# Query halves and pieces of three projection tiles between the pairs of index scores, which use three PSUM pairs

## The chip, the cores and the metric

The kernel runs on one core of one Trainium2 chip. The metric is the device time of one execution in microseconds (us); lower is better. PE is TensorE (matmuls), ACT is ScalarE, DVE is VectorE, POOL is GpSimd, and SP is the engine that starts most of the transfers. Each engine works off its own list of instructions in order, and waits on semaphores that the others raise. `arena` in the rows is the one large SBUF buffer in which nearly all working arrays lie. PSUM has eight banks of 128 x 512 float32; the kernel names them `bank[0]` to `bank[7]`, and two neighbours together `pp[0]` to `pp[3]`.

## What is computed

One decoder block in float32 for 1024 tokens of width 1024. What matters here are the first projections and the choice of keys:

```python
h = rmsnorm(x, norm1_w) * (1.0 + sc1) + sh1          # sc1, sh1 from c through w_ada
proj = h @ w_in
cq, k, v, ki, wi, rq, rf, ri, rg, gates = split(proj)
cq = rmsnorm(cq, q_norm_w)
q  = cq @ w_uq                                        # queries, 8 heads of 64
qi = cq @ w_uq_idx                                    # index queries, 8 heads of 64
# per block of 128 queries, 8 index heads:
logits = einsum('qhd,sd->qhs', qi, ki) * 64**-0.5
score  = einsum('qhs,qh->qs', relu(logits), wi * 8**-0.5)
idx    = top_k(where(causal, score, -inf), 256)       # attention then sees these keys alone
# beside it, the recurrence, 4 heads of 128 channels:
f = lb + (1 - lb) * sigmoid(rf);  g = log(f);  kk = 1 - f;  qq = silu(rq);  vv = ri
rec = rmsnorm(hgrn2(qq, kk, g, vv)) * silu(rg)
# then branches, gates, w_out, and a SwiGLU feed-forward of width 2816
```

## The kernel before

The engines' lists are written out by hand; no scheduler moves anything. Each stage below is the order in which PE has it.

**Projections.** The transposed activations `hT` lie in SBUF as a rounded part and a rest (`hT_hi`, `hT_lo`), and each weight tile of `w_in` (128 columns, 512 KB) is split in the same way: SP loads it into one of two slots of a ring (`Ring`, `plan_tile`), ACT rounds it (`split_to`, L1026, `e_hi`), POOL takes the rest (`split_rests`, L844, `e_lo`). `E` numbers the tiles; even and odd ones use different buffers, so tile e can be rounded only when tile e-2 has been used. A tile of 128 channels is two halves of 512 tokens, and each half is 24 matmuls (8 pieces of the contraction by 3 products, `split_product`, L530 to L532) into `bank[0]` or `bank[1]`; ACT empties it with a sigmoid or silu (`evac`, L1013). `pj_full` and `pj_free` count halves done and halves emptied, in one order for the whole kernel, the `G_` numbers. `rf` h and `rq` h are the forget and query tiles of recurrence head h. `ri` and `rg` are made token by token in all eight banks (`token_major`).

**Index scores** (L1620 to L1632). Query blocks b = 2 to 7 (`SCORED`) are scored against their first 128(b+1) keys, two heads at a time: 24 pairs, 48 heads. The two matmuls of a pair use the upper and the lower 64 rows of the array. A head's logits go to `pp[i % 4]`; ACT takes the relu of head i into one of two buffers (L1141, `sc_relu`), when DVE has added head i-2; DVE multiplies by `wi` and adds into `W[b]` (L2048 and L2051, `sc_added`); POOL masks the diagonal when a block is complete (L856). Behind the 24 pairs come the eight halves of the attention queries (`query_half`, L1489), which ACT copies and stores to DRAM (`to_dram`), 32 small matmuls and 8 wide ones on the late parts of `w_ada` (L1710, L1714), and the tile `rq` 0.

**What follows.** PE makes `ri`, then `rf` 1 and `rq` 1 (`rfq(1)`), then `rg`, then the first four halves of gate tiles, and enters the recurrence of head 0 (`rec_first`, transposes at L1495), which needs two products of DVE (`weigh`, L2123 and L2130). DVE meanwhile searches the 256th largest score of all queries bit by bit (`search`, L2073: 24 rounds of six comparisons over `W[2]` to `W[7]`, with one scan for the recurrence, `cumulate(0)`, after the 12th). In DVE's list `weigh(0, 0)` stands behind the 24th round, and the first round stands behind the last addition of the scores. The remaining rounds lie between steps of the recurrence, where PE alternates one half of a projection tile with one level of the recurrence (`level`, L1672).

## Time and profile before

| what | value |
|---|---|
| median of three runs | 1740.16 us (1739.95, 1740.16, 1743.86) |
| span of the profiled execution | 1740.0 us |
| granted TensorE clock, mean | 0.968 |
| PE busy | 1594.2 us, 92% of the span |
| DVE busy | 1045.0 us, 60% |
| ACT busy | 713.4 us, 41% |
| POOL busy | 492.3 us, 28% |
| share of the chain that ended last | PE 80%, DVE 9%, ACT 4%, waits for nothing shown 3% |

The span runs from the first to the last instruction of the one execution that was profiled; it lies 0.2 us under the median of the runs, so spans and times can be compared directly. Busy shares are averages over stages with different limits: index scores lie at 146 to 194 us on PE, the search of the scores at 199 to 341 us on DVE, and the recurrence of head 0 starts at 369 us. The share of the chain of waits names PE for most of the program, but the answer for one stage has to be read from that stage's rows.

### The profile page before, as it was taken

To read this page: it belongs to the slowest core of one execution; us is meant where nothing else is said; L and a number is where in the kernel's file an instruction comes from. 1 tells how busy PE (TensorE), PEld (TensorE's weight loads), DVE (VectorE), ACT (ScalarE), POOL (GpSimd) and SP (SyncE) were. 2 spreads that over 40 slices of the span, in tenths; PEclk is the share of its full clock that TensorE was granted. 3 is DMA by queue.
4 is the path that set the end of the run, shared out by engine and by line. 5 is a ranking of instruction groups with operands and counts; after the bars stand their busy time and mean duration, and the time that the engine had idled before them with its cause. 6 is when DMAs were issued, how large, how long until landed. Compare 5 with 4: busy or idle time off the path is not lost.

```text
span 1740.0 us, 21047 instructions
## 1 busy us (share of the span) xinstructions
PE 1594.2 (92%) x7451; PEld 1252.3 (72%) x7451; DVE 1045.0 (60%) x1702; ACT 713.4 (41%) x1138; POOL 492.3 (28%) x371
## 2 busy tenths in 40 slices
PE   4897899999999997998999966999999999998996
PEld 2683477888888884445877745788888888887875
DVE  4677999845747487664446577555555555335345
ACT  5325523154666567564012433333333333222232
POOL 1410022243535332231000036445545543002001
PEclk8998999999999999999999978999999999999998
DMA  9562211221211221021452401232322323843441
GB/s 329 172 252 61 73 37 49 85 86 49 67 55 52 82 83 75 1 49 64 145 197 94 153 27 49 73 98 74 96 72 72 95 74 108 302 145 110 145 174 67
DMA packets 133931, 177.89 MB, mean 102 GB/s; under 512 B 9566, under 2 KB 91609, under 8 KB 133852
## 3 DMA queue, kind: packets, MB, share of 16 engines
q1 hardware_dynamic: 125210, 157.98, 28.0%
q10 hardware_dynamic: 8066, 16.78, 2.5%
q0 software_dynamic: 576, 2.10, 0.3%
q8 instruction: 47, 0.77, 0.2%
q14 instruction: 32, 0.26, 0.0%
HBM read 143.79 MB, written 32.52 MB: 101 GB/s over the span
## 4 chain that ended last, share of the span: by engine, by line
PE 80%; DVE 9%; ACT 4%; issue 3%; SPq 2%; DMA 2%; POOL 1%; DVEq 0%; ACTq 0%; POOLq 0%
PE pp L530 23%; PE pp L532 22%; PE pp L531 22%; PE pp L1672 3%; PE pp L1489 2%; DVE arena L2051 2%; PE pp L1811 2%; PE pp L1495 2%; PE pp L1781 2%; DVE cb_lo L2423 1%; DVE arena L2250 1%; SPq L648 1%; DVE h_part L2398 1%; DMA raw<-in_w_out 1%; DVE h_raw L2021 0%
## 5 line engine op out<-in xcount | busy, mean ns | idle before, releaser
L530 PE MATMUL pp<-cb_hi,wp_hi 128*128 128x512 f32 x616 | 244.9, 398 | 29.3 <-DVE cb_lo L2423 16.5
L943 POOL TENSOR_TENSOR wp_sum<-raw 128x512 f32<-128x512 f32 x110 | 146.7, 1341 | 396.1 <-PE pp L532 393.6
L532 PE MATMUL pp<-cb_hi,wp_lo 128*128 128x512 f32 x616 | 243.7, 396 | 0.0
L531 PE MATMUL pp<-cb_lo,wp_hi 128*128 128x512 f32 x616 | 243.6, 395 | 0.0
L2407 DVE TENSOR_TENSOR wp_lo<-wp_sum,wp_hi 128x512 fp32r<-128x512 f32 x110 | 92.7, 845 | 161.4 <-ACT wp_hi L1380 161.4
L844 POOL TENSOR_TENSOR e_lo<-arena,e_hi 128x1024 fp32r<-128x1024 f32 (+1 forms) x38 | 96.0, 2526 | 294.5 <-ACT e_hi L1026 294.5
L530 PE MATMUL pp<-hT_hi,e_hi 128*128 128x512 f32 x416 | 168.1, 404 | 7.5 <-POOL hT_lo L836 6.1
L2073 DVE TENSOR_SCALAR_CACHE_REDUCE arena<-arena,bound 128x384 bf16<-128x384 f32 (+2 forms) x192 | 169.4, 942 | 0.8
L532 PE MATMUL pp<-hT_hi,e_lo 128*128 128x512 f32 x416 | 164.2, 395 | 0.0
L531 PE MATMUL pp<-hT_lo,e_hi 128*128 128x512 f32 x416 | 164.2, 395 | 0.0
L530 PEld LDWEIGHTS pp<-cb_hi,wp_hi 128*128 128x128 f32 x616 | 118.3, 192 | 55.9 <-issue 31.2
L530 PE MATMUL pp<-w_hi,hid_hi 128*128 128x512 f32 x352 | 139.0, 395 | 9.8 <-issue 5.9
L1380 ACT ACTIVATE wp_hi<-wp_sum 128x512 fp32r<-128x512 f32 x110 | 69.5, 632 | 171.3 <-POOL wp_sum L943 171.3
L2509 DVE TENSOR_TENSOR w_lo<-raw,w_hi 128x1024 fp32r<-128x1024 f32 x44 | 55.9, 1271 | 139.4 <-ACT w_hi L1445 139.4
L532 PE MATMUL pp<-w_hi,hid_lo 128*128 128x512 f32 x352 | 138.6, 394 | 0.0
L531 PE MATMUL pp<-w_lo,hid_hi 128*128 128x512 f32 x352 | 138.5, 393 | 0.0
L531 PEld LDWEIGHTS pp<-cb_lo,wp_hi 128*128 128x128 f32 x616 | 118.4, 192 | 24.8
L532 PEld LDWEIGHTS pp<-cb_hi,wp_lo 128*128 128x128 f32 x616 | 118.0, 192 | 25.3
L1445 ACT ACTIVATE w_hi<-raw 128x1024 fp32r<-128x1024 f32 x44 | 46.7, 1060 | 177.9 <-PE pp L532 177.9
L530 PEld LDWEIGHTS pp<-hT_hi,e_hi 128*128 128x128 f32 x416 | 78.9, 190 | 25.9 <-issue 7.2
L1495 PEld LDWEIGHTS pp<-ident,arena 128*128 128x128 f32 x432 | 48.4, 145 | 67.3 <-issue 37.9
L1495 PE MATMUL pp<-ident,arena 128*128 128x128 f32 x432 | 65.5, 289 | 30.3 <-DVE arena L1974 10.5
(258 smaller groups left out, 3259.4 us busy)
## 6 DMA issues: line engine op xcount, KB each, us to landing
arena<-in_w_ada SPq DMA_DIRECT2D x48, 512.0 KB, 8.2
raw<-in_w_ffn_down SPq DMA_DIRECT2D x44, 512.0 KB, 3.5
arena<-in_w_in SPq DMA_DIRECT2D x33, 512.0 KB, 3.8
raw<-in_w_ffn_gate SPq DMA_DIRECT2D x22, 512.0 KB, 4.6
raw<-in_w_ffn_up SPq DMA_DIRECT2D x22, 512.0 KB, 5.1
hidden_t<-stage SPq DMA_DIRECT2D x22, 512.0 KB, 3.1
hid_in<-hidden_t SPq DMA_DIRECT2D x44, 256.0 KB, 3.7
gates_t<-arena ACTq DMA_DIRECT2D x32, 256.0 KB, 2.1
```

Of the source, the lines that this page charges most:

```text
L530: nc.tensor.matmul(out, ah, bh, start=start and k == 0, stop=False)
L531: nc.tensor.matmul(out, ah, bl, start=False, stop=False)
L532: last = nc.tensor.matmul(out, al, bh, start=False, stop=stop and k == len(pairs) - 1)
L844: pool.tensor_tensor(lo, raw_tile, hi.bitcast(F32), ALU.subtract).then_inc(e_lo_ready, 1)
L943: pool.tensor_tensor(wp_sum[n % 4], ff_weight(m, a), ff_weight(m, b), op).then_inc(sum_ready, 1)
L1380: act.activation(wp_hi[n % 4][:, :], src, ACT.Copy).then_inc(hi_ready, 1)
L1445: act.activation(w_hi[(u + 1) % 2][:, :], raw[:, u % 4, :], ACT.Copy).then_inc(hi_ready, 1)
L1495: last = pe.transpose(dst[:, c * P:(c + 1) * P], a, ident[:, :])
L1672: last = pe.matmul(bank[6 + u % 2][:, c * 64:(c + 1) * 64], z[:, c * P:(c + 1) * P], later[:, c, :, 1, :], start=True, stop=True)
L2073: dve.tensor_scalar(chosen[counts[0] % 2][:, 0:n], W[b], bound[:, j:j + 1].bitcast(F32), None, ALU.is_ge, ALU.add, accum_out=count[:, j:j ...
L2407: dve.tensor_tensor(wp_lo[n % 4][:, :], src, wp_hi[n % 4][:, :].bitcast(F32), ALU.subtract).then_inc(lo_ready, 1)
L2509: dve.tensor_tensor(w_lo[(u + 1) % 2][:, :], raw[:, u % 4, :], w_hi[(u + 1) % 2][:, :].bitcast(F32), ALU.subtract).then_inc(lo_ready, 1)
```

## The change

PE's list in the stage of the index scores is written anew. After each of the pairs 0 to 7 stands one of the eight query halves, and after each of the pairs 10 to 21 stands half of a half (12 matmuls, `tile_part`) of the tiles `rf` 1, `rq` 0 and `rq` 1, in this order. Pairs 8, 9, 22 and 23 have nothing behind them. `bank[0]` and `bank[1]` (`pp[0]`) serve these pieces, so the scores rotate through `pp[1]` to `pp[3]`, and pair p waits for the relu of the first head of pair p-1, where it waited for the second head of pair p-2. ACT empties the piece behind pair p-1 after the two relus of pair p. The halves of `rf` 0 are emptied before the index queries are copied, not after. POOL takes the rests of the three tiles before the masks of blocks 2, 4 and 6. SP loads `rf` 1, `rq` 0, `rq` 1 and then `ri`. What stood behind the scores (eight query halves, `rq` 0, `rf` 1, `rq` 1) is gone from there.

```diff
--- before.py
+++ after.py
@@ -416,11 +416,14 @@
     G_UQ = G_RF0 + 2
-    G_RQ0 = G_UQ + 8
-    G_RFQ = [None, G_RQ0 + 2, G_RQ0 + 14, G_RQ0 + 26]
-    RF_DONE = [G_RF0 + 2] + [g + 2 for g in G_RFQ[1:]]
-    RQ_DONE = [G_RQ0 + 2] + [g + 4 for g in G_RFQ[1:]]
-    G_GATE = [g + 4 for g in G_RFQ[1:]]
+    G_RF1 = G_UQ + 8
+    G_RQ0 = G_RF1 + 2
+    G_RQ1 = G_RQ0 + 2
+    G_FIRST = G_RQ1 + 2
+    G_RFQ = [None, None, G_FIRST + 8, G_FIRST + 20]
+    RF_DONE = [G_RF0 + 2, G_RF1 + 2] + [g + 2 for g in G_RFQ[2:]]
+    RQ_DONE = [G_RQ0 + 2, G_RQ1 + 2] + [g + 4 for g in G_RFQ[2:]]
+    G_GATE = [G_FIRST] + [g + 4 for g in G_RFQ[2:]]
     G_GATE.append(G_GATE[2] + 8)
@@ -472,9 +475,10 @@
         ring.add(name, slot, T["w_uq_idx" if name == "uqi" else "w_uq"][0].rearrange("(k p) c -> p k c", p=P), ring_uq[slot], done)
+    plan_tile(("rf", 1), C_RF + P)
     plan_tile(("rq", 0), C_RQ)
+    plan_tile(("rq", 1), C_RQ + P)
     plan_rows("ri", [(C_RI, RW)])
-    plan_rf_rq(1)
     plan_rows("rg", [(C_RG, RW)])
@@ -486,6 +490,11 @@
         E_GROUP[("rf", h)], E_GROUP[("rq", h)] = RF_DONE[h] - 2, RQ_DONE[h] - 2
+    FILL_AFTER = {p: [("query", p)] for p in range(8)}
+    for i, name in enumerate((("rf", 1), ("rq", 0), ("rq", 1))):
+        for x in range(4):
+            FILL_AFTER[10 + 4 * i + x] = [("tile", name, x // 2, x % 2)]
     for q in range(4):
@@ -849,8 +858,9 @@
         for n, b in enumerate(SCORED):
-            if n == 1:
-                split_rests(("rq", 0), ("rq", 0))
+            if n in (0, 2, 4):
+                name = {0: ("rf", 1), 2: ("rq", 0), 4: ("rq", 1)}[n]
+                split_rests(name, name)
             pool.wait_ge(sc_added, NIH * (n + 1))
@@ -1105,13 +1115,14 @@
         act.activation(rstd[:, 16:24], ss[:, 24:32], ACT.Sqrt).then_inc(root_ready, 1)
+        act.wait_ge(cqt_full, 4)
+        for hf in range(2):
+            evac(G_RF0 + hf, sgT[0][:, hf * HALF:(hf + 1) * HALF], bank[hf], ACT.Sigmoid)
         act.wait_ge(ada_summed, 25)
...
                 act.activation(qiT[:, m, hf * HALF:(hf + 1) * HALF], bank[6 + hf], ACT.Copy).then_inc(qi_free, 1)
-        for hf in range(2):
-            evac(G_RF0 + hf, sgT[0][:, hf * HALF:(hf + 1) * HALF], bank[hf], ACT.Sigmoid)
         spills = [0]
@@ -1131,26 +1142,41 @@
         act.wait_ge(ada_summed, len(LATE_STEPS) + 2)
-        i = 0
-        for b in SCORED:
+        def fill_out(piece):
+            if piece[0] == "query":
+                x = piece[1]
+                to_dram(G_UQ + x, ACT.Copy, qD[x // 2, :, (x % 2) * HALF:(x % 2 + 1) * HALF], over=spill_q)
+                return
+            _, name, hf, part = piece
+            if part == 0:
+                return
+            cols = slice(hf * HALF, (hf + 1) * HALF)
+            if name == ("rf", 1):
+                evac(G_RF1 + hf, sgT[1][:, cols], bank[hf], ACT.Sigmoid)
+            elif name == ("rq", 0):
+                evac(G_RQ0 + hf, rqT[0][:, cols], bank[hf], ACT.Silu)
+            else:
+                evac(G_RQ1 + hf, rqT[1][:, cols], bank[hf], ACT.Silu)
+            if hf == 1:
+                split_to(E[name] + 2)
+        for i, (b, h) in enumerate([(b, h) for b in SCORED for h in range(NIH)]):
             n = P * (b + 1)
-            for h in range(NIH):
-                act.wait_ge(sc_full, i + 1)
-                if i >= 2:
-                    act.wait_ge(sc_added, i - 1)
-                act.activation(relu_buf[i % 2][:, 0:n], pp[i % 4][:, 0:n], ACT.Relu).then_inc(sc_relu, 1)
-                i += 1
-                if i == 12:
-                    split_to(E[("rq", 0)])
-        for x in range(8):
-            to_dram(G_UQ + x, ACT.Copy, qD[x // 2, :, (x % 2) * HALF:(x % 2 + 1) * HALF], over=spill_q)
-        def rfq(h):
-            for k, (dst, f) in enumerate(((sgT[h % 2], ACT.Sigmoid), (rqT[h % 2], ACT.Silu))):
-                split_ahead((("rf", "rq")[k], h))
-                for hf in range(2):
-                    g = G_RFQ[h] + 2 * k + hf
-                    evac(g, dst[:, hf * HALF:(hf + 1) * HALF], bank[g % 2], f)
+            act.wait_ge(sc_full, i + 1)
+            if i >= 2:
+                act.wait_ge(sc_added, i - 1)
+            act.activation(relu_buf[i % 2][:, 0:n], pp[1 + i % 3][:, 0:n], ACT.Relu).then_inc(sc_relu, 1)
+            if i == 9:
+                split_to(E[("rf", 1)])
+            if i == 19:
+                split_to(E[("rq", 0)])
+            if i % 2 and i > 1:
+                for piece in FILL_AFTER.get(i // 2 - 1, ()):
+                    fill_out(piece)
+        for piece in FILL_AFTER.get(len(SCORED) * NIH // 2 - 1, ()):
+            fill_out(piece)
         def logf(h):
@@ -1232,15 +1258,12 @@
         act.dma_start(g2_d, g2_tile[0:1, :]).then_inc(g2_stored, 16)
-        for hf in range(2):
-            evac(G_RQ0 + hf, rqT[0][:, hf * HALF:(hf + 1) * HALF], bank[hf], ACT.Silu)
-        split_to(E[("ri", 0)])
+        split_to(E[("ri", 1)])
         logf(0)
-        split_to(E[("rf", 1)])
+        split_to(E[("rg", 0)])
         for t in range(NT):
...
             act.activation(ri_tok[:, t, :], bank[t], ACT.Copy).then_inc(ks_read, 1)
-        rfq(1)
         split_to(E[("gate", 0, 0)])
@@ -1564,6 +1587,8 @@
                 for t in range(NT):
+                    if n == 2 and q == 0:
+                        pe.wait_ge(ks_read, NT + t + 1)
                     cols = slice(t * P, (t + 1) * P)
@@ -1586,8 +1611,6 @@
                     pe.wait_ge(ks_read, g - G_RF0 + 1)
-                if g - G_RFQ[1] in (0, 1):
-                    pe.wait_ge(ks_read, NT + 1 + g % 2)
                 cols = slice(hf * HALF, (hf + 1) * HALF)
@@ -1617,26 +1640,37 @@
             whole(bank[g % 2], [(w_q[:, k, m * P:(m + 1) * P], cqT[:, k, hf * HALF:(hf + 1) * HALF]) for k in range(2)]).then_inc(pj_full, 1)
+        def tile_part(name, hf, part):
+            e, g = E[name], E_GROUP[name] + hf
+            if part == 0:
+                if hf == 0:
+                    pe.wait_ge(e_lo_ready, e + 1)
+                pe.wait_ge(pj_free, g - 1)
+            cols = slice(hf * HALF, (hf + 1) * HALF)
+            last = split_product(bank[g % 2], [(e_hi[e % 2][:, k * P:(k + 1) * P], e_lo[e % 2][:, k * P:(k + 1) * P],
+                                                hT_hi[:, k, cols], hT_lo[:, k, cols]) for k in range(4 * part, 4 * part + 4)], part == 0, part == 1)
+            if part:
+                last.then_inc(pj_full, 1)
         for p, (b, hp) in enumerate([(b, hp) for b in SCORED for hp in range(NIH // 2)]):
             n = P * (b + 1)
-            if p == 0:
-                pe.wait_ge(pj_free, G_RF0 + 2)
             if p >= 2:
-                pe.wait_ge(sc_relu, 2 * p - 2)
+                pe.wait_ge(sc_relu, 2 * p - 1)
+            elif p == 1:
+                pe.wait_ge(sc_relu, 1)
             for c0 in range(0, n, HALF):
...
                 for e in range(2):
-                    last = pe.matmul(pp[(2 * p + e) % 4][:, c0:c1], qiT[HD * e:HD * (e + 1), hp, b * P:(b + 1) * P], kiT[HD * e:HD * (e + 1), c0:c1],
+                    last = pe.matmul(pp[1 + (2 * p + e) % 3][:, c0:c1], qiT[HD * e:HD * (e + 1), hp, b * P:(b + 1) * P], kiT[HD * e:HD * (e + 1), c0:c1],
                                      start=True, stop=True)
...
                         last.then_inc(sc_full, 1)
-        pe.wait_ge(sc_relu, len(SCORED) * NIH - 3)
-        for x in range(8):
-            query_half(x)
-        def rfq(h):
-            one_tile(("rf", h), G_RFQ[h])
-            one_tile(("rq", h), G_RFQ[h] + 2)
+            for piece in FILL_AFTER.get(p, ()):
+                if piece[0] == "query":
+                    query_half(piece[1])
+                else:
+                    tile_part(*piece[1:])
         def half(x):
@@ -1713,14 +1747,10 @@
             last.then_inc(part_full, 1)
-        one_tile(("rq", 0), G_RQ0)
         pe.wait_ge(mod_read, 5)
-        pe.wait_ge(pj_free, G_RFQ[1])
+        pe.wait_ge(pj_free, G_FIRST)
         pe.wait_ge(sc_relu, len(SCORED) * NIH)
         token_major(1, "ri", RW)
-        rfq(1)
-        pe.wait_ge(pj_free, G_RFQ[1] + 4)
-        pe.wait_ge(ks_read, 2 * NT)
         token_major(2, "rg", RW)
```

The helpers' lines move by nine or more: L530 to L532 are L539 to L541 in the changed kernel, L1489 is L1512, L1629 is L1665, L1710 and L1714 are L1744 and L1748, L1013 is L1023, L1026 is L1036, L1141 is L1170, L844 is L853, L856 is L866.

PE at the first pairs of the scores, before (`pp0` to `pp3` are the PSUM pairs; L1629 is a score matmul of one head):

```order
L1629 MATMUL pp0<-arena 128x384 [waits pj_free,ring_full0,qi_free]
L1629 MATMUL pp1<-arena 128x384
L1629 MATMUL pp2<-arena 128x384
L1629 MATMUL pp3<-arena 128x384
L1629 MATMUL pp0<-arena 128x384 [waits sc_relu]
```

The same place after (L1512 are the two matmuls of a query half):

```order
L1665 MATMUL pp1<-arena 128x384 [waits ring_full0,qi_free]
L1665 MATMUL pp2<-arena 128x384
L1512 MATMUL pp0<-arena 128x512 [waits pj_free]
L1512 MATMUL pp0<-arena 128x512
L1665 MATMUL pp3<-arena 128x384 [waits sc_relu]
```

The wait for `rf` 0's halves (`pj_free`) is gone from the first pair, a query half stands behind it, and the second pair waits for a relu.

PE from the last scores to the token-by-token projection, before:

```order
L1629 MATMUL pp<-arena 128x512 x16
L1489 MATMUL pp<-arena 128x512 x16
L1710 MATMUL pp<-vrows,arena 128x1 x16
L1714 MATMUL pp<-arena,vrows 128x512 x4
L530 MATMUL pp<-hT_hi,e_hi_130 128x512
```

and after (L541 is the last matmul of the last piece):

```order
L541 MATMUL pp<-hT_hi,e_lo_132 128x512
L1665 MATMUL pp<-arena 128x512 x8
L1744 MATMUL pp<-vrows,arena 128x1 x16
L1748 MATMUL pp<-arena,vrows 128x512 x4
L539 MATMUL pp<-e_hi_129,hT_hi 128x512
```

The query halves and the tile `rq` 0 are gone from behind the scores; `ri` follows the late parts directly.

ACT around pairs 8 and 9, after (L1170 is the relu of a head, L1023 empties a query half, L1141 stores it, L1036 rounds a weight tile; before, this stretch is eight relus of 128x640 in a row):

```order
L1170 ACTIVATE arena<-pp 128x640 [waits sc_added,sc_full] x2
L1023 ACTIVATE arena<-pp 128x512 [waits pj_full,spilled1]
L1141 DMA queries_t<-arena 128x512 [waits pj_free]
L1170 ACTIVATE arena<-pp 128x640 [waits sc_added,sc_full] x2
L1036 ACTIVATE e_hi_129<-arena 128x1024 [waits pj_full,ring_full0]
L1170 ACTIVATE arena<-pp 128x640 [waits sc_added,sc_full] x4
```

The last query half is emptied between the relus of pairs 8 and 9, and tile `rq` 0 is rounded behind head 19, before the relu that pair 11 waits for.

## Rows read from the trace of the kernel before

**Rows 1.** The page: span, and busy time, share and instructions of PE and DVE

```profile
span 1740.0 us, 21047 instructions
PE 1594.2 (92%) x7451; PEld 1252.3 (72%) x7451; DVE 1045.0 (60%) x1702; ACT 713.4 (41%) x1138; POOL 492.3 (28%) x371
```

**Rows 2.** Windows: stretch, length, busy PE, PEld, DVE, ACT, POOL, then clock, DMA, GB/s

```profile
146.10:194.30 48.20, 38.01 (x160) 15.24 (x161) 40.01 (x45) 33.54 (x47) 5.22 (x6) 0.90 0.00 1
194.30:228.80 34.50, 34.07 (x122) 20.64 (x120) 33.67 (x77) 11.64 (x16) 2.52 (x3) 0.95 0.27 91
228.80:233.10 4.30, 0.14 (x2) 0.04 (x1) 4.30 (x9) 4.10 (x5) 2.35 (x1) 1.00 0.00 0
233.10:368.60 135.50, 134.81 (x577) 109.30 (x578) 108.57 (x259) 34.36 (x43) 37.06 (x18) 0.99 0.25 72
368.60:447.00 78.40, 76.47 (x430) 65.98 (x429) 42.93 (x83) 46.03 (x49) 30.20 (x20) 1.00 0.19 54
```

**Rows 3.** Timeline of DVE (start, us, what): scores end, search, first products of the recurrence

```profile
189.93 9.62 DVE L2051 SCALAR_TENSOR_TENSOR arena<-arena,wi 128x1024 f32<-128x1024 f32 x7 [0.48 <-ACT arena L1141]
199.47 0.61 DVE L2073 TENSOR_SCALAR_CACHE_REDUCE arena<-arena,bound 128x384 bf16<-128x384 f32 x1
...
341.08 0.17 DVE L2081 SCALAR_TENSOR_TENSOR bound<-bound,drop 128x6 int32<-128x6 int32 x1
357.32 1.23 DVE L2123 TENSOR_TENSOR arena<-arena 128x1024 f32<-128x1024 f32 x1 [16.07 <-ACT arena L1165]
358.47 1.22 DVE L2130 TENSOR_TENSOR arena<-arena 128x1024 f32<-128x1024 f32 x1
```

**Rows 4.** Timeline of PE: the first transposes of the recurrence of head 0

```profile
368.60 0.60 PE L1495 MATMUL pp<-ident,arena 128*128 128x128 f32 x4
```

**Rows 5.** Timeline of PE: pairs of scores, query halves, late parts (x counts two passes each)

```profile
171.32 1.56 PE L1629 MATMUL pp<-arena 64*128 64x512 f32 x8 [0.52 <-ACT arena L1141]
...
192.38 1.99 PE L1629 MATMUL pp<-arena 64*128 64x512 f32 x8 [0.45 <-ACT arena L1141]
194.30 3.70 PE L1489 MATMUL pp<-arena 128*128 128x512 f32 x8
198.43 10.57 PE L1489 MATMUL pp<-arena 128*128 128x512 f32 x24 [0.43 <-ACT arena L1013]
208.83 3.63 PE L1710 MATMUL pp<-vrows,arena 128*128 128x1 f32 x32
```

**Rows 6.** Timeline of PE: half a tile, between two levels of the recurrence

```profile
387.29 0.47 PE L530 MATMUL pp<-hT_hi,e_hi 128*128 128x512 f32 x1
...
392.98 0.55 PE L1672 MATMUL pp<-arena 128*128 128x64 f32 x4
```

**Rows 7.** Timelines of ACT and PE: the start of the scores

```profile
142.95 0.60 ACT L1112 ACTIVATE arena<-pp 128x512 f32<-128x512 f32 x1 [1.12 <-PE pp L1489]
...
144.86 1.08 ACT L1013 ACTIVATE arena<-pp 128x512 f32<-128x512 f32 x2
...
146.09 6.73 PE L1629 MATMUL pp<-arena 64*128 64x384 f32 x20 [3.18 <-ACT arena L1013]
```

**Rows 8.** Groups of ACT at 146 to 220 us: relu by size, emptying a bank

```profile
L1141 ACT ACTIVATE arena<-pp 128x1024 f32<-128x1024 f32 x8 | 8.1, 1024 | 2.5 <-DVE arena L2051 2.5
L1013 ACT ACTIVATE arena<-pp 128x512 f32<-128x512 f32 x8 | 4.8, 596 | 7.1 <-PE pp L1489 5.6 <-DMA queries_t<-arena 1.1 <-ACT arena L1013 0.4
```

**Rows 9.** DMA issues at 142 to 232 us: KB each, median us to landing

```profile
arena<-in_w_in SPq DMA_DIRECT2D x3, 512.0 KB, 4.1
```

**Rows 10.** Timelines of POOL and DVE: a split of weights beside additions of scores

```profile
156.99 2.35 POOL L844 TENSOR_TENSOR e_lo<-arena,e_hi 128x1024 fp32r<-128x1024 f32 x1 [2.56 <-ACT e_hi L1026]
157.43 5.02 DVE L2051 SCALAR_TENSOR_TENSOR arena<-arena,wi 128x512 f32<-128x512 f32 x4 [0.44 <-ACT arena L1141]
```

**Rows 11.** Windows of PE elsewhere: idle, then the start after it (length, busy, clock, DMA)

```profile
1068.00:1074.80 6.80, 0.59 (x3) 0.90 0.00 0
1074.80:1080.30 5.50, 5.45 (x13) 0.50 0.58 161
```

## The prediction, made before the changed kernel ran

> **What bounds the kernel now.** I read the page first, then the windows, then the timelines of the engines that meet at one place. The page says PE, busy 1594.2 of 1740.0 us [rows 1]. The windows say where PE is not: in the stage of the index scores, 146.1 to 194.3 us, PE is busy 38.0 of 48.2 us while DVE is busy 40.0 [rows 2]. There the additions of DVE set the pace, and the change wants to fill PE's gaps. So the question is who uses what PE gains. The reader should look at DVE next [rows 3]. Its last addition ends at 199.5 us, the search of the scores starts at 199.47, and runs without a gap until 341.25 (341.08 + 0.17): 141.8 us. Then DVE waits 16.07 us, and makes the two products that the recurrence of head 0 starts from, 357.32 to 359.69, 2.37 us. PE needs them at 368.60 [rows 4]. Had nothing else been in the way, DVE could have delivered them at 343.6. DVE is thus 25.0 us ahead of PE at this meeting point, and no more. Between the two stages PE is full (134.8 of 135.5 us), and behind the meeting point it is full again (76.5 of 78.4) [rows 2], so a start of the recurrence that comes later moves the end by as much: the levels alternate with halves of tiles in PE's list, and nothing there can be taken forward.
>
> The search cannot start before the last score is added. Each microsecond by which the scores end later is paid out of the 25.0, and beyond them it is paid in full.
>
> **The change, part by part.** *What PE does in the scores.* A pair of 1024 columns takes 1.92 us to the next start (192.38 to 194.30), and 128 columns less are 0.21 us less (1.99 against 1.56 for two steps) [rows 5]: 1.92, 1.71, 1.49, 1.28, 1.07 and 0.85, four of each, 33.3 us. Six query halves take 10.40 us (198.43 to 208.83), one 1.73, eight 13.9 [rows 5]. Half a tile is 24 matmuls in 5.69 us (387.29 to 392.98), one piece of 12 is 2.85, twelve pieces are 34.1 [rows 6]. That is 81.3 us without any wait. For a change between the 64-row matmuls of a pair and the 128-row ones of a piece I add 0.1 us for each of 20 pieces, 2.0; no row shows this alternation, and the nearest are the starts in rows 5, where 1.99 of busy time stand in 1.92 and a start after a wait costs 0.1 to 0.2; bounds 0 and 4.
>
> *The waits.* With three PSUM pairs, pair p needs the relu of the first head of pair p-1. Where a piece of 1.73 or 2.85 us lies between them, this relu (0.49 to 1.02 us, [rows 8]) is done before the piece is: nothing. ACT's other work in such a cycle, a second relu, 0.60 for emptying a bank [rows 8] and a DMA issue, is about 2.1 us in a cycle of 2.6 or more: hidden too. Pairs 8 and 9 have no piece behind them, and pairs 9 and 10 wait for relu and addition of the heads before: 2 us, from the pace of the additions there; bounds 0 and 4. Queued behind the loading of tile `rq` 0 on ACT (behind head 19) is head 20's relu, for which pair 11 waits. The load can start when the last query half is done, near 165 us, a load lands 4.1 us later [rows 9], and pair 10 with its piece covers it: nothing, but up to 3 if it lands late.
>
> *The start.* ACT empties `rf` 0 earlier, so PE no longer waits for the two sigmoids at 144.86 to 145.94, but for the last index query, which is copied at 143.55 [rows 7]. The scores start at 143.7 instead of 146.09: 2.4 us gained.
>
> *The sum for the scores.* PE leaves them at 143.7 + 81.3 + 2.0 + 2.0 = 229.0. Pair 22 then ends at 227.1 (229.0 less one pair), its first relu at 228.4, and four additions of 1.37 (9.62 / 7, [rows 3]) end at 233.9; the last bank and a weight tile that ACT handles between these relus make it 234.2. Before it was 199.5: 34.7 us later.
>
> *The meeting point.* 234.2 + 141.8 + 2.37 + 0.2 = 378.6 against 368.6: **10.0 us late**. The 25.0 us ahead are gone. PE itself comes there early: it goes on at about 232.7 (last relu), needs 8.6 for the late parts (the 34.5 us of the window from 194.3 to 228.8 [rows 2] less 14.5 for the query halves, up to 208.83, and 11.4 for a tile), 1.1 for ACT's copies, and then what lay in the 135.5 us [rows 2] less two tiles (22.8) and 0.7 for a wait between them: 354.4 us. PE is 14.2 us early and idles 24 us. The gain is there, and stands in front of the wait for DVE. The wait of 4.16 us for `ri` before 233.1 goes as well and is counted in this.
>
> *The clock.* After an idle stretch of 6.3 us elsewhere PE ran 5.5 us at 0.50 of its clock, 1.2 GHz, and then at 2.4 again [rows 11]. A restart after 24 us of idling should look like it. PE is the bound behind it, so half of 5.5 us, 2.7, is lost; I take 2.4, bounds 1.5 and 2.8.
>
> *Beside this.* POOL's splitting of a tile lengthens additions that run beside it: four of 512 columns took 5.02 us [rows 10], nearly what four of twice the size take (5.5). This occurred once before and occurs three times now, but DVE has slack in the scores after the change: nothing, bound 3. The query stores move under the scores, and are no load on anything. Halves of gate tiles, levels and all that follows are unchanged.
>
> Total: 10.0 + 2.4 = 12.4 us on 1740.2, the median, which the profiled span of 1740.0 stands for: **1752.5 us**.
>
> *A rule weighed.* Rows 2 show two regimes side by side, one with DVE as the most used engine and PE at 79%, one with PE at 99%, and the change mixes work of the second into the first. The Trainium skill, page Perfetto Trace Analysis, section Optimization Strategy, says that in kernels with several regimes "performance may be improved by interleaving those regimes". By that rule PE's gaps are what counts, and the result would be that of the first rival below. The rows of this case speak against it, since the second regime holds the search of DVE, which is as long as PE's work there and can't start until the first regime is over.
>
> **The rivals.**
>
> *PE's list decides (faster).* If the recurrence started when PE arrives, the gain would be 14.2 us: 1726. For it speaks that PE heads the chain of waits for most of the program and that DVE idled 16 us at the meeting point. It needs the search to end by 352 us, so the last addition by 210, and any gain at all needs it by 224.5. PE's work in the stage would have to be 10 us smaller than its rows say: for instance if pieces ran inside the hand-overs of the pairs. Against it: score matmuls leave no columns free, and 13.9 + 34.1 us of pieces are four times the 10.2 us of PE's idle time.
>
> *Nothing measurable.* The scores end at 224.5 to 229.5 and the restart costs little: 1740 to 1745. The switches and the waits at pairs 8 to 10 would both have to be free, and the pairs cheaper than their starts say.
>
> *The three PSUM pairs stall PE.* If relu, addition and emptying don't fit under a piece, each of some 22 pairs waits, 0.5 us or more: scores end at 245, result near 1764. It decides where ACT's list for a cycle is longer than 2.6 us. Speaks for it: the first eight cycles have only half a microsecond to spare.
>
> *The change doesn't do what it says.* The load of `rq` 0 or the rests of POOL come late, and PE waits for tiles in mid-scores: 3 to 6 us more, 1755 to 1759.
>
> **How the numbers follow.** Forecast 0.70; PE's list decides 0.05; nothing measurable 0.09; PSUM stalls 0.09; tiles late 0.07. Bounds of the forecast: switches -2 to +2, waits -2 to +2, POOL 0 to +3, restart -0.9 to +0.4, and a stretch of halved clock inside the scores, which happened there before (clock 0.90, [rows 2]), 0 to +3. They will not all fall on one side: 1747 to 1758. With part of the neighbours on both sides the range is 1745.5 to 1759. A measurement can tell about 0.3%, 5.2 us, from no change. Slower by more than that: forecast, stalls and late tiles, 0.86 less a little of the forecast's edge, so 0.85. Within: 0.09 and some of the edge, 0.10. Faster 0.05.
>
> **What would show it.** In the profile after: the first score matmul near 143.7 us; PE at 90% or more in the scores; last addition near 234; rounds of the search still without gaps, ending near 376; PE idle for some 24 us in front of the first transposes, with DVE's second product as what ended it, near 378.6; a halved clock right behind it; and from there all stages 12 us later than before. I am wrong if the search ends before 366, if PE does not idle there, or if the distance shrinks again further on.

## The result, and the profile of the changed kernel

The changed kernel takes **1758.57 us** (median; 1757.70 to 1759.04), the kernel before 1740.54 (1739.95 to 1743.86) beside it. The ratio is 1.0095, 95% interval 1.0082 to 1.0107: slower, by 18.0 us, where the prediction had 12.4. The median lies 0.4 us inside the upper end of the stated range, 1759. The profiled execution has a span of 1757.1 us, 17.1 more than [rows 1]. Its device time is 1758.94 us: the span of an execution is some 1.8 us shorter than its time, so below spans are compared with spans and times with times; that the two can be compared directly, as was said of the kernel before, is not so.

The page of the changed kernel, span and busy time of the engines, and the engines' shares of the chain that ended last:

```profile
span 1757.1 us, 21045 instructions
PE 1597.1 (91%) x7451; PEld 1252.6 (71%) x7451; DVE 1051.0 (60%) x1702; ACT 709.3 (40%) x1137; POOL 491.9 (28%) x371
...
PE 74%; DVE 16%; ACT 3%; issue 3%; SPq 2%; DMA 2%; POOL 1%; ACTq 0%; DVEq 0%; POOLq 0%
```

Its windows, columns as in [rows 2]: the scores with all pieces, the late parts, PE's list up to the recurrence, the idle stretch, the restart, and the rest of head 0:

```profile
143.35:232.93 89.58, 84.60 (x337) 44.99 (x337) 45.66 (x49) 46.63 (x68) 8.97 (x8) 1.00 0.17 53
232.93:246.30 13.37, 12.26 (x40) 8.34 (x41) 13.16 (x25) 2.23 (x3) 7.15 (x5) 0.62 0.27 78
246.30:357.08 110.78, 110.78 (x480) 90.07 (x480) 108.91 (x256) 30.41 (x37) 24.77 (x11) 1.00 0.23 70
357.08:384.00 26.92, 0.17 (x2) 0.03 (x1) 26.25 (x62) 1.88 (x2) 1.21 (x1) 0.56 0.03 10
384.00:387.50 3.50, 3.50 (x17) 3.50 (x18) 0.61 (x1) 1.70 (x3) 3.50 (x4) 0.50 0.00 0
387.50:446.80 59.30, 59.30 (x328) 51.06 (x328) 38.54 (x80) 30.07 (x30) 20.78 (x15) 1.00 0.18 54
```

PE was at 79% in the scores before [rows 2] and is at 94% now, and it comes to the recurrence at 357.08, where it used to come at 368.60 [rows 4]. Then it stands still for 26.9 us, while DVE is busy for 26.3 of them. DVE's timeline says with what (it answers to [rows 3]):

```profile
232.00 2.67 DVE L2081 SCALAR_TENSOR_TENSOR arena<-arena,wi 128x1024 f32<-128x1024 f32 x2 [0.59 <-ACT arena L1170]
234.59 0.60 DVE L2103 TENSOR_SCALAR_CACHE_REDUCE arena<-arena,bound 128x384 bf16<-128x384 f32 x1
...
381.29 0.17 DVE L2111 SCALAR_TENSOR_TENSOR bound<-bound,drop 128x6 int32<-128x6 int32 x1
381.49 1.23 DVE L2153 TENSOR_TENSOR arena<-arena 128x1024 f32<-128x1024 f32 x1
382.63 1.22 DVE L2160 TENSOR_TENSOR arena<-arena 128x1024 f32<-128x1024 f32 x1
```

The 16.07 us that DVE waited in front of the products [rows 3] are gone: the first product starts as soon as the search is done. The wait stands on PE now, on the line that answers to [rows 4]:

```profile
384.00 1.94 PE L1518 MATMUL pp<-ident,arena 128*128 128x128 f32 x8 [26.75 <-DVE arena L2160]
```

The times along this path, before and after:

| | before | after | later by |
|---|---|---|---|
| search starts | 199.47 | 234.59 | 35.1 |
| search takes (to its last operation's end) | 141.8 | 146.9 | 5.1 |
| DVE waits, then first product | 357.32 | 381.49 | 24.2 |
| first transposes of the recurrence | 368.60 | 384.00 | 15.4 |
| from there to the end of the span | 1371.4 | 1373.1 | 1.7 |

15.4 + 1.7 are the 17.1 us. The 1.7 is the restart: 3.5 us at a granted clock of 0.50 (1.2 GHz), behind an idle stretch, cost half of themselves. From the first transposes to the next half of a tile PE takes 4.29 us (384.00 to 388.29) where it took 2.58 (368.60 to 371.18).

### The profile page after: what moved, and what is told of

The parts are those of the page before. It is cut to its first block, busy times and chain, and to the rows that moved or that the text cites. A ratio compares the mean times of both kernels' runs of the same rounds, so it can differ in the third digit from the quotient of the medians.

```text
span 1757.1 us, 21045 instructions
## 1 busy us (share of the span) xinstructions
PE 1597.1 (91%) x7451; PEld 1252.6 (71%) x7451; DVE 1051.0 (60%) x1702; ACT 709.3 (40%) x1137; POOL 491.9 (28%) x371
## 4 chain that ended last, share of the span: by engine, by line
PE 74%; DVE 16%; ACT 3%; issue 3%; SPq 2%; DMA 2%; POOL 1%; ACTq 0%; DVEq 0%; POOLq 0%
PE pp L539 20%; PE pp L541 20%; PE pp L540 20%; DVE arena L2103 7%; PE pp L1706 3%; PE pp L1512 2%; PE pp L1518 2%; PE pp L1665 2%; PE pp L1811 2%; PE pp L1841 2%; DVE cb_lo L2453 1%; DVE arena L2280 1%; DVE drop L2109 1%; SPq L657 1%; DVE h_part L2428 1%
## 5 line engine op out<-in xcount | busy, mean ns | idle before, releaser
L539 PE MATMUL pp<-cb_hi,wp_hi 128*128 128x512 f32 x616 | 245.1, 398 | 29.3 <-DVE cb_lo L2453 16.4
L541 PE MATMUL pp<-cb_hi,wp_lo 128*128 128x512 f32 x616 | 243.6, 395 | 0.0
L853 POOL TENSOR_TENSOR e_lo<-arena,e_hi 128x1024 fp32r<-128x1024 f32 (+1 forms) x38 | 94.8, 2497 | 297.6 <-ACT e_hi L1036 297.6
L539 PE MATMUL pp<-hT_hi,e_hi 128*128 128x512 f32 x416 | 169.1, 407 | 7.4 <-POOL hT_lo L845 6.0
L541 PE MATMUL pp<-hT_hi,e_lo 128*128 128x512 f32 x416 | 164.3, 395 | 0.0
L539 PEld LDWEIGHTS pp<-cb_hi,wp_hi 128*128 128x128 f32 x616 | 118.4, 192 | 56.0 <-issue 31.2
L539 PE MATMUL pp<-w_hi,hid_hi 128*128 128x512 f32 x352 | 139.1, 395 | 9.8 <-issue 5.9
L541 PE MATMUL pp<-w_hi,hid_lo 128*128 128x512 f32 x352 | 138.6, 394 | 0.0
L541 PEld LDWEIGHTS pp<-cb_hi,wp_lo 128*128 128x128 f32 x616 | 118.2, 192 | 25.3
L539 PEld LDWEIGHTS pp<-hT_hi,e_hi 128*128 128x128 f32 x416 | 78.8, 189 | 30.2 <-issue 11.8
```

Source lines behind the costliest of these rows:

```text
L539: nc.tensor.matmul(out, ah, bh, start=start and k == 0, stop=False)
L541: last = nc.tensor.matmul(out, al, bh, start=False, stop=stop and k == len(pairs) - 1)
L853: pool.tensor_tensor(lo, raw_tile, hi.bitcast(F32), ALU.subtract).then_inc(e_lo_ready, 1)
```

## The experiments

Each was timed in rounds beside the kernel before. One thing has to be known for absolute times in their traces: in five of the profiled executions (e_one, e_drop_stt, e_after_start, e_small_b, e_small_b22) what stands at 38.9 us in the changed kernel's comes 2.6 to 3.0 us earlier, in a part of the program that they share with it, and small differences are added up to the first score. The times of the first score are given where it matters.

### Is it the search that the recurrence waits for?

**e_after_early20** is the changed kernel with four of the search's 24 early rounds made behind the first products.

```
-        EARLY = 24
+        EARLY = 20
```

> The changed kernel with the search cut elsewhere: 20 of its 32 rounds stand in front of the recurrence instead of 24, the other 12 are spread over the recurrence in half rounds (EARLY = 20). Nothing else differs. Theory (search decides where the recurrence starts): the 20th round ends 4 x 5.8 us earlier, at 358, the products at 361, PE is there at 357: recurrence starts 23 us earlier than in the changed kernel, and without the long idle stretch there is no halved clock behind it, 1.7 us more: about 1734 us. Rival (the rounds that are moved show up in full in the recurrence, where DVE is the partner of PE in each level): 1750 to 1758.

Measured 1744.77 us, ratio to before 1.0021 (1.0011 to 1.0031). The first product starts at 360.81 instead of 381.49, the recurrence at 363.31 instead of 384.00: 20.7 us for four rounds of 5.7 us, less the half round that then stands ahead of the products, and with 0.8 us of an earlier first score (142.58). The search decides, that is shown. But the stretch from the recurrence to the end grows from 1373.1 to 1379.6 us, so some 6.5 of it come back, and the time is 11 us above the 1734 that was expected.

**e_before_early20** is the control, the same edit in the kernel before.

> The kernel before with EARLY at 20 in place of 24: four rounds of the search are made behind the first products, in the recurrence. A control for the same edit in the changed kernel, which brought the recurrence forward by 20.7 us and lost 6 to 7 of them again behind it. Theory (before the change the search isn't what the recurrence waits for, PE's list is; the moved rounds cost 6 to 7 us wherever they are moved from): the recurrence starts at 368 to 369 as before, the stretch behind it is 6 to 8 us longer, 1746 to 1748.5. Rival (the moved rounds find free time of DVE in the recurrence, and the 7 us there were a matter of the changed kernel): 1739 to 1742.

Measured 1744.70 us, ratio 1.0011 (0.9998 to 1.0023). The recurrence starts at 366.85, 1.75 earlier than before; 1.06 of that was there at the first score (145.03). So before the change the search is not what is waited for. The stretch behind it grew by 3.8 us, not 6 to 8; the median, 1.9 us above the kernel before, agrees with the smaller figure. Moved rounds cost about a microsecond each here.

### How much of the work may stand in the scores?

**e_one** keeps the query halves and one tile between the pairs, and puts the pieces of the two others behind pair 23, after the last scores. **e_q07** does it with all three tiles, so that only the eight query halves are left in the scores. All use three PSUM pairs.

```
-            FILL_AFTER[10 + 4 * i + x] = [("tile", name, x // 2, x % 2)]
+            FILL_AFTER.setdefault(10 + 4 * i + x if i < 1 else 23, []).append(("tile", name, x // 2, x % 2))
```

(`i < 0` in e_q07, where POOL splits `rq` 1 behind the last masks.)

> Dose of one tile: as e_q07, and the four pieces of the tile rf 1 behind pairs 10 to 13 as in the changed kernel, the pieces of rq 0 and rq 1 behind the last pair. Theory (search decides): last addition near 215.7, search 141.8 to 146.9 us, products done at 360 to 365, PE there at 356; the recurrence starts at 360 to 365 against 368.6 before and 384.0 in the changed kernel: 1732 to 1738 us. Rival (PE's list decides): same as e_q07 within 1 us.

> One part of the change alone: the eight query halves stay behind pairs 0 to 7 of the scores, all twelve pieces of the three projection tiles stand behind the last pair (in the order rf 1, rq 0, rq 1); three PSUM pairs as in the changed kernel. Theory (the recurrence starts at the later of PE's arrival and last addition + search + products): pairs 0 to 7 end at 166.3 us as in the changed kernel, from there the additions set the pace as before, last addition near 205.5, search done at 347 to 353, products at 350 to 355; PE arrives near 357 (201 + 34 for the tiles + 8.6 + 1.1 + 112), so PE decides, 11.6 us earlier than the 368.6 of before: 1729 us, between 1727 and 1732. Rival (mixing pieces into the scores with three PSUM pairs costs time by itself, whatever the search does): a third of the changed kernel's loss or more, 1745 or higher.

| | first score | last addition ends | first product | PE ready | recurrence starts | median, ratio |
|---|---|---|---|---|---|---|
| before | 146.09 | 199.55 | 357.32 | 368.60 | 368.60 | 1 |
| e_q07 | 142.01 | 212.24 | 358.45 | 362.64 | 362.64 | 1740.59, 1.0002 (0.9986 to 1.0017) |
| e_one | 139.84 | 219.74 | 367.68 | 360.62 | 370.19 | 1748.83, 1.0045 (1.0027 to 1.0063) |
| changed | 143.35 | 234.67 | 381.49 | 357.08 | 384.00 | 1758.57, 1.0095 (1.0082 to 1.0107) |

The order is as expected: with no tile PE decides, with one the search does, with three it does by 26.7 us. The sizes are not: both expectations had the last addition 4 to 7 us earlier (some 8 us, counted from the first score), and both times are over 10 us above the forecasts, 1729 and 1732 to 1738. e_q07 gains nothing that can be told from noise, though its recurrence starts 6.0 us earlier. Why the scores take longer than expected is shown by PE's timeline of e_q07, at pairs without a piece:

```profile
178.74 1.56 PE L1666 MATMUL pp<-arena 64*128 64x512 f32 x8 [0.89 <-ACT arena L1171]
181.20 1.56 PE L1666 MATMUL pp<-arena 64*128 64x512 f32 x8 [0.89 <-ACT arena L1171]
...
200.30 1.99 PE L1666 MATMUL pp<-arena 64*128 64x512 f32 x8 [1.11 <-ACT arena L1171]
203.39 1.99 PE L1666 MATMUL pp<-arena 64*128 64x512 f32 x8 [1.11 <-ACT arena L1171]
```

With three PSUM pairs a pair of 768 columns takes 2.45 us and one of 1024 takes 3.09, each with a wait for the relu of the first head. PE's own time for them is 1.49 and 1.92 [rows 5], and two additions of 1024 columns are 2.75 us of DVE [rows 3]; neither gives the pace. ACT's timeline of e_q07 does:

```profile
202.32 1.94 ACT L1171 ACTIVATE arena<-pp 128x1024 f32<-128x1024 f32 x2 [1.15 <-PE pp L1666]
```

These two relus of 1024 columns begin when the pair that started at 200.30 is done, the first takes 1.02 us and ends at 203.34, and the next pair starts at 203.39. A pair and the relu of its first head take turns, and this is slower than the slower of them. The additions have no part in it: here ACT waits for PE, where in the kernel before it waited for DVE, 17 times between 170 and 194 us.

### What does the third PSUM pair cost by itself?

**e_before_3pp** is the kernel before with three PSUM pairs and nothing else; the query halves and tiles stay behind the scores.

```
-                act.activation(relu_buf[i % 2][:, 0:n], pp[i % 4][:, 0:n], ACT.Relu).then_inc(sc_relu, 1)
+                act.activation(relu_buf[i % 2][:, 0:n], pp[1 + i % 3][:, 0:n], ACT.Relu).then_inc(sc_relu, 1)
...
-            if p >= 2:
-                pe.wait_ge(sc_relu, 2 * p - 2)
+            if p >= 1:
+                pe.wait_ge(sc_relu, max(1, 2 * p - 1))
```

> The kernel before with one part of the change: scores rotate through pp1 to pp3 instead of four PSUM pairs, pair p waits for the relu of the first head of pair p-1. No pieces between the pairs. Theory: the additions of DVE set the pace, one PSUM pair less changes nothing: 1740.5 us within 2. Rival (the third waiting place is what costs): PE waits 0.3 to 0.5 us more per pair, the scores end 7 to 12 us later on PE, and since PE decides in this kernel it is 1747 to 1752.

Measured 1761.33 us, ratio 1.0119 (1.0099 to 1.0139): the rival. Its windows and its waits in the scores:

```profile
145.40:186.40 41.00, 30.80 (x80) 11.19 (x80) 19.74 (x26) 16.40 (x30) 3.23 (x4) 0.50 0.02 5
186.40:213.60 27.20, 17.60 (x80) 6.88 (x80) 20.79 (x20) 17.02 (x20) 0.59 (x2) 1.00 0.00 1
...
PE pp L1629 <- ACT arena L1141: 19.1, 23, 1.1
```

PE waits for a relu in front of 23 of 24 pairs, and its clock is halved for 41 us. The last score is 20 us later than before. About half of this is the clock: PE is busy for 48.4 us in these two windows, for the matmuls that took 38.0 before [rows 2], and its waits for relus are 19.1 us, where they were 10.2. In the changed kernel, where pieces stand between the pairs, the waits are 2.8 us in 3 and the clock is full throughout (1.00 from 143.35 to 232.93). So the pieces hide the cost of the buffer that they need; where they leave gaps (in front of pairs 9, 10 and 23) it is back.

### What is the earlier start worth?

**e_after_start** is the changed kernel with `rf` 0 emptied behind the index queries again, as before the change.

```
-        act.wait_ge(cqt_full, 4)
-        for hf in range(2):
-            evac(G_RF0 + hf, sgT[0][:, hf * HALF:(hf + 1) * HALF], bank[hf], ACT.Sigmoid)
...
+            if p == 0:
+                pe.wait_ge(pj_free, G_RF0 + 2)
```

> The changed kernel with tile `rf` 0 emptied behind the index queries again, as before the change, so that PE starts the scores behind the two sigmoids (near 146 us in place of 143.4). Theory (DVE's last addition starts the search, and everything in the scores hangs on where PE starts): all of the scores and the recurrence are 2.4 to 2.7 us later, 1760.5 to 1762. Rival (the gain at the start was swallowed by waits in the scores): 1758 to 1759.5.

Measured 1761.28 us, ratio 1.0112 (1.0094 to 1.0130). PE waits 3.18 us for ACT ahead of the first score in place of 0.69, 2.5 us more, and from the first score to the last addition it takes 93.0 us in place of 91.3, because the clock is halved from 143.0 to 146.4 behind that wait. The median is 2.7 us above the changed kernel's, as the theory has it, and the trace shows the term of the prediction (2.4) that it was to test; by the times alone it isn't shown, since the intervals of the two ratios overlap (1.0082 to 1.0107 for the changed kernel).

### Why does the search take 5.1 us longer?

The groups of DVE over the search in the changed kernel name the operation (columns: line, operation, shapes, count, busy us, mean ns, idle before):

```profile
L2103 DVE TENSOR_SCALAR_CACHE_REDUCE arena<-arena,bound 128x384 bf16<-128x384 f32 (+1 forms) x144 | 126.7, 942 | 0.8
...
L2109 DVE TENSOR_SCALAR drop<-count 128x6 int32<-128x6 f32 x24 | 11.3, 471 | 0.8
```

and the same two groups in the kernel before:

```profile
L2073 DVE TENSOR_SCALAR_CACHE_REDUCE arena<-arena,bound 128x384 bf16<-128x384 f32 (+1 forms) x144 | 126.7, 943 | 0.8
...
L2079 DVE TENSOR_SCALAR drop<-count 128x6 int32<-128x6 f32 x24 | 6.2, 259 | 0.8
```

The counting operations are as long as before. All 5.1 us are in the 24 small ones that form `drop`. The timelines of DVE and POOL, side by side at one of them:

```profile
350.85 1.77 DVE L2109 TENSOR_SCALAR drop<-count 128x6 int32<-128x6 f32 x1
...
350.18 2.41 POOL L853 TENSOR_TENSOR e_lo<-arena,e_hi 128x1024 fp32r<-128x1024 f32 x1 [5.71 <-ACT e_hi L1036]
```

DVE's operation begins while POOL subtracts, and ends at 352.62, 0.03 us behind POOL's 352.59. So it is with each of the five that begin beside an operation of POOL (2.17, 2.05, 0.75, 1.32 and 1.77 us); the other 19 take 0.17. That is 7.2 us in all, where two such meetings had cost the kernel before 2.1. How many of the small operations meet POOL is a matter of how the two lists happen to lie: in the traces in which POOL's operation is whole, `drop` and `bound` together are held for 2.1 to 8.3 us.

**e_drop_stt** writes the operation in another form, with a third operand in place of the constant.

```
-            link(dve.tensor_scalar(drop[:, 0:NS], count[:, 0:NS], float(TOPK), 2.0 ** (31 - r) if r else -1.0, ALU.is_lt, ALU.mult))
+            link(dve.scalar_tensor_tensor(drop[:, 0:NS], count[:, 0:NS], float(TOPK), pw[:, r:r + 1].broadcast_to([P, NS]), ALU.is_lt, ALU.mult))
```

> The changed kernel, with the small operation of the search that forms `drop` (128x6, 23 times before the recurrence starts) written as a scalar_tensor_tensor whose third operand is a constant tile, filled by POOL in the setup; the values are the same, all else is unchanged. In the changed kernel this tensor_scalar took 2.0 to 2.2 us instead of 0.17 wherever an operation of POOL's weight split ran beside it, 7.2 us in all, and the search took 146.9 us instead of 141.8. Theory (this form with these operands is what POOL stretches, and the search is on the path): the stretch goes or stays below 2 us in sum, the search ends near 376, the recurrence starts 5 to 7 us earlier, 377 to 379, and the time is 1751 to 1753.5. Rival (POOL's traffic stretches whatever small operation of DVE it meets): the new form is stretched too, and the time stays at 1757.5 to 1759.5. Second rival (the stretch is not on the path): the stretch goes and the time stays.

Measured 1760.12 us, ratio 1.0109 (1.0086 to 1.0131): nothing gained. The new form is held as well:

```profile
L2112 DVE SCALAR_TENSOR_TENSOR drop<-count,pw 128x6 int32<-128x6 f32 x24 | 11.4, 474 | 0.8
```

The theory that this form alone is held falls. **e_chunks** makes POOL's operation shorter instead: four subtractions of 256 columns for one of 1024.

```
-                pool.tensor_tensor(lo, raw_tile, hi.bitcast(F32), ALU.subtract).then_inc(e_lo_ready, 1)
+                for c in range(4):
+                    part = slice(256 * c, 256 * (c + 1))
+                    ins = pool.tensor_tensor(lo[:, part], raw_tile[:, part], hi[:, part].bitcast(F32), ALU.subtract)
+                ins.then_inc(e_lo_ready, 1)
```

> The changed kernel, with POOL's subtraction that makes the second part of a weight tile (128x1024, 2.40 us) written as four subtractions of 256 columns. In the changed kernel every small operation of the search that began beside such a subtraction ended 0.02 to 0.03 us behind POOL's operation: five of them, 7.2 us more than their 0.17 each. Theory (the small operation is held until POOL's operation ends): held ones end with a quarter, so none is longer than 0.8 us, the extra falls from 7.2 to 1.5 to 3.5 us, the search takes 142 to 144.5 us, and the time is 1753.5 to 1756.5. Rival (it is held for as long as POOL works on the tile, or more quarters catch more operations): the extra stays at 6 us or more and the time at 1757.5 to 1759.5.

Measured 1760.53 us, ratio 1.0116 (1.0093 to 1.0138). The mechanism is as the theory says, the time is not. Its groups of DVE over the search:

```profile
L2117 DVE SCALAR_TENSOR_TENSOR bound<-bound,drop 128x6 int32<-128x6 int32 x24 | 5.4, 227 | 0.8
L2115 DVE TENSOR_SCALAR drop<-count 128x6 int32<-128x6 f32 x24 | 4.6, 191 | 0.8
L2147 DVE TENSOR_TENSOR_SCAN arena<-scan_gate,arena 128x1024 f32<-128x1024 f32 x1 | 2.8, 2797 | 0.0
```

`drop` has 0.5 us too much, `bound` 1.4 (24 took 4.0) and the scan 0.5 (it took 2.3): 2.4 for 7.2. The first product starts 4.7 us earlier (376.76), and so does the recurrence (379.27). This shows what the 5.1 us are: time in which an operation of DVE stands until POOL's operation ends. The rows tell which are held: the small `drop` in both forms, the small two-operand `bound`, the scan, an addition of the scores (two of 640 columns took 3.52 us beside POOL at 172.99, and 1.87 without); not the 144 counting operations. The Trainium skill, page SBUF — State Buffer, section Who interferes with whom, has this: VectorE and GpSimd share a pair of ports. An operation of VectorE with two inputs in SBUF contends for it with an operation of GpSimd that reads SBUF, and `tensor_scalar` can, in a mode in which the one that comes first has the pair for its whole instruction and the other "fully blocks"; "not the form that also writes out its accumulator", which the counting is. The trace agrees for each kind of operation named above: 144 counting operations were not held, the others were.

Why the 4.7 us are not in the time: behind the recurrence's start the trace of e_chunks has two stretches of halved clock where the changed kernel has none, as two of its windows show:

```profile
614.00:619.00 5.00, 5.00 (x28) 4.82 (x29) 1.78 (x2) 3.88 (x6) 4.69 (x6) 0.66 0.17 66
...
679.00:684.00 5.00, 4.03 (x12) 1.70 (x13) 1.23 (x6) 2.88 (x5) 0.95 (x2) 0.66 0.00 0
```

Each is 3.4 us at 0.50, up to 1.7 lost. From the recurrence's start to the end it takes 1376.9 us in place of 1373.1. Its six timed executions run from 1756.83 at a mean clock of 0.965 to 1765.85 at 0.960. Whether the halved stretches are chance or come with this POOL pattern, these runs do not tell.

### Can the change be made to pay?

Two things follow from these runs: a piece should be free if it fits into the wait for the relu, and the search must end before PE arrives. **e_small** cuts the pieces to that measure: sixteen single matmuls of the query halves behind pairs 0 to 15, eight pieces of `rf` 1 with 6 matmuls behind pairs 16 to 23, and `rq` 0 and `rq` 1 behind the last pair.

```
-    FILL_AFTER = {p: [("query", p)] for p in range(8)}
+    FILL_AFTER = {p: [("query", p // 2, p % 2)] for p in range(16)}
...
+        for x in range(8 if i == 0 else 4):
+            if i == 0:
+                FILL_AFTER.setdefault(16 + x, []).append(("tile", name, x // 4, 2 * (x % 4), 2 * (x % 4) + 2))
+            else:
+                FILL_AFTER.setdefault(23, []).append(("tile", name, x // 2, 4 * (x % 2), 4 * (x % 2) + 4))
```

> The changed kernel with smaller pieces: sixteen quarter pieces of a query (one matmul of 512 columns each) behind pairs 0 to 15, eight pieces of tile `rf` 1 (6 matmuls) behind pairs 16 to 23, and both halves of `rq` 0 and `rq` 1 behind pair 23, after the last scores. The same work in all, three PSUM pairs. Theory (a piece costs nothing as long as it fits into the wait of PE for the relu, and it also keeps the clock up, which falls to a half for 41 us where three PSUM pairs stand without pieces): the last addition ends at 209 to 213, the search is done by 352 to 358, PE arrives at 353 to 358 and decides with it; 1727 to 1733, faster than both kernels by 0.4% or more. Rival (with three PSUM pairs PE's wait comes anyway and the clock falls in it): pairs take 2.6 or more, last addition at 216 to 222, 1740 to 1748.

Measured 1740.32 us (1732.04 to 1744.42), ratio 0.9986 (0.9969 to 1.0004). The trace does what the theory says: PE is full and at full clock through 45 us of the scores, the last addition ends at 208.86, the recurrence starts at 357.04, 11.6 us earlier than in the kernel before. Windows of the scores and of what follows them:

```profile
160.00:205.00 45.00, 45.00 (x186) 20.55 (x184) 31.34 (x32) 28.08 (x38) 1.17 (x4) 1.00 0.18 55
205.00:215.00 10.00, 5.03 (x16) 3.71 (x15) 9.02 (x16) 4.65 (x5) 6.00 (x4) 0.74 0.20 53
```

What a piece costs can be read from the starts of the pairs. One of a single matmul (1.06 us) makes a pair of 768 columns 2.55 us, where e_q07 had 2.45 without a piece; one of 6 matmuls (1.60 us) makes a pair of 1024 columns 3.52 us instead of 3.09. These 0.43 us are about what it is longer than the wait of 1.11 that it fills. But the time is not in the range expected, 1727 to 1733: the profiled span is 1733.2, 6.8 us gained of 11.6, because the stretch behind the recurrence's start is 4.8 us longer than before, and the median gains 2.5. The waits name one thing that can be mended, in the second window:

```profile
PE pp L542 <- POOL e_lo L856: 5.0, 1, 5.0
```

**e_small_b** lets POOL split `rq` 0 ahead of the last masks (ACT's part behind head 37). **e_best** has POOL's quarters as well.

```
-            if i == 41:
+            if i == 37:
                 split_to(E[("rq", 0)])
...
+            if n == 5:
+                split_rests(("rq", 0), ("rq", 0))
```

> The kernel with small pieces, whose only wait of PE in and behind the scores above 1 us was 5.0 us for POOL's split of tile `rq` 0 (it stood behind the last mask), with the clock halved for 6.9 us from there. Here the split of `rq` 0 is made by ACT behind head 37 and by POOL ahead of the last masks. Theory (PE's list decides in that kernel, by 2 us over the search): the wait and the halved clock go, PE arrives at 349 to 352, the search then decides at 353 to 357, 1 to 3 us gained, median 1736 to 1739. Rival (the median of that kernel is 7 us above its profiled run because the halved clock comes anyway, elsewhere): 1739 to 1742.

> The kernel of the run before in this list, with POOL's subtractions in quarters as well. Theory (search and PE's list are both near the end of the stage, and quarters take 2 to 4 us from the search): the recurrence starts at 350 to 354 in place of 357.0, and the median is 1733 to 1737, faster than both kernels. Rival (the search has no part in it, or the clock takes it back): the same as that kernel within 1.5 us.

e_small_b: 1735.74 us, 0.9962 (0.9948 to 0.9977), faster. (One of its eight executions took 4077.95 us, at a clock of 1.00; it is not in the ratio, and nothing on record says why. The other seven lie between 1733.71 and 1736.62.) PE is ready at 347.78 and idles 9.6 us for the search, whose first product starts at 355.07; for 8.2 us its small operations were held by POOL (`drop` 6.1, `bound` 2.1). e_best: 1737.28 us, 0.9975 (0.9962 to 0.9988). Its recurrence starts at 354.68, 2.9 us earlier than in e_small_b although its scores started 3.4 us later, and PE idles 4.3 us; the median shows none of it, and the two intervals overlap.

**e_small_b22** is e_small_b with `EARLY = 22`: two rounds of the search go behind the products, so that search and PE meet.

> The kernel with small pieces and the earlier split of tile `rq` 0, with EARLY at 22 in place of 24: two rounds of the search are made behind the first products. In the kernel without this PE was ready at 347.8 us and the recurrence started at 357.6, with the clock halved from 351.1 to 361.3. Theory (search and PE's list are near each other only there; two rounds of 5.7 us move the search 11.5 us forward, so that PE decides again, and moved rounds cost 1 to 2 us each later): the recurrence starts at 347.5 to 350.5, PE does not idle 3 us ahead of it, 2 to 4 us are lost later in the recurrence, and the time is 1728.5 to 1733, below the kernel without it. Rival (the moved rounds and the halved clock in the recurrence take back what is gained, as with four rounds): 1734 to 1737.

Measured **1727.25 us** (1722.45 to 1732.00), ratio 0.9923 (0.9905 to 0.9941): 14.3 us faster than the kernel before, and some 30 faster than the changed one. Windows: scores, up to the recurrence, and behind its start:

```profile
143.00:206.20 63.20, 62.50 (x243) 27.76 (x242) 44.70 (x48) 41.20 (x60) 6.57 (x7) 1.00 0.19 59
206.20:346.33 140.13, 137.95 (x608) 111.11 (x606) 137.70 (x319) 38.44 (x48) 35.63 (x18) 1.00 0.23 66
346.33:420.00 73.67, 73.67 (x413) 63.82 (x414) 48.84 (x87) 41.23 (x42) 30.92 (x22) 1.00 0.17 51
```

and all waits of PE from 143 us to there:

```profile
PE pp L542 <- ACT arena L1265: 1.1, 1, 1.1
PE pp L1525 <- DVE arena L2170: 1.1, 1, 1.1
PE pp L1675 <- ACT arena L1177: 0.7, 2, 0.5
```

PE and DVE are both busy for 98% of the time from 206 to 346 us, with full clock. The profiled span, 1720.6 us, has the 3 us of an early start in it, and the gain of 14.3 us has the earlier emptying of `rf` 0 in it as well. That the moved rounds alone don't bring it is shown by e_before_early20.

## Why the prediction was right, and where its sizes were off

- **Direction and mechanism.** PE fills up in the scores, the search starts later and becomes what the recurrence waits for, PE idles in front of it. Shown by the trace and by e_after_early20; the row of e_one, e_q07 and the changed kernel shows it by doses.
- **The start.** 143.7 forecast, 143.35 measured; e_after_start measures the term.
- **PE in the scores.** Forecast 85.3 us up to 229.0; PE leaves the last pair at 230.7. Of these 87.4 us, 2.8 are waits (2.0 forecast: those ahead of pairs 9 and 10 came to 1.7, and 1.1 ahead of pair 23 had been left out), so matmuls and switches take 84.6 instead of 83.3: a query piece stands for 1.92 us and a tile piece for 2.94 to 3.01 in place of 1.73 and 2.85, some 0.15 each, within the bounds. The waits were put down to the pace of the additions; the runs without pieces show that they are for the relu alone.
- **The last addition.** 234.2 forecast, 234.67 measured. This term was nearly exact, because pieces hide the relu; the rival with PSUM stalls did not occur. e_before_3pp shows how near it was: without pieces the same three pairs cost 20 us, half of it by the clock. The prediction's "nothing" for the waits was right for pieces of 1.73 us and more, and the reason it gave (the relu is done first) is the one shown.
- **The search: the step that was mis-sized.** "234.2 + 141.8" took over the length from before, and it came out at 146.9. The prediction did see POOL lengthen additions [rows 10] and priced it at nothing because DVE has slack *in the scores*; it did not ask where else DVE and POOL run beside each other once DVE has no slack. Its own rows would have given a price: from 194.3 to 368.6 us POOL is busy for 41.9 of 174.3 us [rows 2], so 5 or 6 of 24 small operations begin beside it, and each is held for half of POOL's 2.35 us [rows 10] on average. That is an estimate of 6 to 7 us, where the kernel before happened to have 2.1. The bound of 3 for POOL was for the additions alone. So the measured time lies inside the range in part by luck: 5.1 us came from a place for which no bound had been set, while switches, waits and restart each came out within their bounds. How much the search would be held could not be told ahead to better than some us, as the 2.1 to 8.3 us of the variants show.
- **PE's arrival.** 354.4 forecast, 357.08 measured: clock halved over the late parts, 233.9 to 244.1 us (0.62 in the second window above), which with ACT's copies took 13.4 us instead of 9.7; the rest took 110.8 instead of 112.0. It costs nothing, since PE waits for DVE.
- **The restart.** 2.4 forecast, 1.7 measured: 3.5 us at halved clock and not 5.5 as in [rows 11].
- **Sum.** 35.1 + 5.1 - 25.0 + 0.2 = 15.4, and 1.7 behind it, against 10.0 and 2.4.

Against the first rival the prediction called 48.0 us of pieces four times PE's 10.2 us of idle time; it is 4.7 times, which strengthens the argument. That rival had the gain come through if the search ended by 352 us. e_small_b22 has its first product at 343.8 and gets it: what spoke against the change was not interleaving, but how much of it was done. Of the rule on mixing regimes that the prediction weighed, the runs show both sides: with all three tiles in the scores it costs 18.0 us, with one tile and the queries, in pieces that fit the waits or exceed them by at most 0.5 us, and two rounds of the search moved, it gains 14.3.

Left open: why stretches of halved clock appear between 580 and 790 us, 3 to 14 us in all, in the traces of ten of the variants, and not in those of the two kernels, e_q07 and e_before_3pp. They go with the length of what follows the start of the recurrence: without them it is 1371.4 to 1373.1 us, with them 1374.1 to 1379.6; moved rounds and restarts are in part of these. Nor is it settled why the medians of e_q07, e_small, e_best and e_small_b22 lie 3 to 7 us above their profiled executions' times; in three of the four the profiled execution is the fastest of all, which may be chance. So the starts of the recurrence are firm to tenths of a us, and what a variant gains in time only to some us.
